# Moving a broadcast head gain from VectorE tables to one GpSimd multiply per item

### Which function is being tuned?

```python
def rms_norm(x, g):
    x32 = x.astype(jnp.float32)
    y = x32 * lax.rsqrt(jnp.mean(x32 * x32, axis=-1, keepdims=True) + NORM_EPS)
    return (y * g.astype(jnp.float32)).astype(x.dtype)

def partial_rope(x, cos, sin):          # first 16 of 64 dims of a head
    ...
    rot = jnp.concatenate([x1 * c - x2 * s, x2 * c + x1 * s], axis=-1).astype(x.dtype)
    return jnp.concatenate([rot, x[..., ROT_DIM:]], axis=-1)

aq, ak, av, iq, ik, iw, bq, bk, bv = jnp.split(proj, SPLIT_OFFSETS, axis=-1)
aq = partial_rope(rms_norm(aq.reshape(b, s, A_HEADS, A_HEAD_DIM), g_qa[layer]), cos, sin)
ak = partial_rope(rms_norm(ak, g_ka[layer])[:, :, None], cos, sin)[:, :, 0]
iq = partial_rope(iq.reshape(b, s, IDX_HEADS, IDX_DIM), cos, sin)      # no gain
ik = partial_rope(rms_norm(ik, g_idx_k[layer])[:, :, None], cos, sin)[:, :, 0]
...
q1 = partial_rope(rms_norm(bq[:, :, :, 0], g_qb[layer]), cos, sin)     # q2 likewise
k1 = partial_rope(rms_norm(bk[:, :, :, 0], g_kb[layer]), cos, sin)     # k2 likewise
```

### What was edited?

The normalisation's gain is a vector of 64 per kind of head. Before, it was dealt with on DVE in two ways. For the queries (aq, bq) it was folded beforehand: its part for the rotated dimensions into tables of cosines and sines (`gtab`), the rest into the gain of the keys that they meet; so a query item had one multiply (by the root). A key item (kvi, bk) had two, the second by its gain. Now every normalised item has one multiply by the root on DVE and one by its gain on GpSimd, in the whole head, ahead of the rotation, which waits for a new semaphore `gained`; the tables and their making are gone. There are 16 normalised items, four each of kvi, aq, bq and bk.

```diff
--- before.py
+++ after.py
@@ -300,7 +300,6 @@
         cyc = place("cyc", [P, T, HALF], F32)
         cosr = place("cosr", [P, T, ROT], F32)
         sinr = place("sinr", [P, T, ROT], F32)
-        gtab = place("gtab", [P, 2, 2, T, ROT], F32, offset=at["free"])
         selm = place("selm", [P, T, E], F32, offset=at["free"])
         one_t = place("one_t", [P, TOPE, E], F32, offset=at["free"] + 512)
         lamv = place("lamv", [P, 4, HD], F32)
@@ -378,6 +377,7 @@
         summed = sem("summed")
         rooted = sem("rooted")
         scaled = sem("scaled")
+        gained = sem("gained")
         roped = sem("roped")
         heads_hi = sem("heads_hi")
         heads_lo = sem("heads_lo")
@@ -512,15 +512,8 @@
         def gain_of(u):
             if name_of(u) == "kvi":
                 return gh[:, 3:5, :]
-            return gh[:, 2:3, :].to_broadcast([P, 8, HD])
-
-        def rope_tables(u):
-
-            t = ITEMS[u][1]
-            if name_of(u) in ("aq", "bq"):
-                n = ("aq", "bq").index(name_of(u))
-                return gtab[:, n, 0, t, :], gtab[:, n, 1, t, :]
-            return cosr[:, t, :], sinr[:, t, :]
+            n = {"aq": 0, "bq": 1, "bk": 2}[name_of(u)]
+            return gh[:, n:n + 1, :].to_broadcast([P, 8, HD])
 
         def wait_raw(eng, u):
 
@@ -771,6 +764,11 @@
                     if st[1] == POOL_SPLITS[0]:
                         pool.wait_ge(w_lo, st[1])
                     split_w_lo(pool, st[1])
+                elif st[0] == "norm" and st[1] in NORMED:
+                    u = st[1]
+                    _, view = heads_of(u)
+                    pool.wait_ge(scaled, NORMED.index(u) + 1)
+                    pool.tensor_tensor(view, view, gain_of(u), ALU.mult).then_inc(gained, 1)
                 elif st[0] == "sums" and st[1] in NORMED:
                     u = st[1]
                     n, _ = heads_of(u)
@@ -1182,29 +1180,25 @@
                     k = NORMED.index(u)
                     n, view = heads_of(u)
                     dve.wait_ge(rooted, k + 1)
-                    ins = dve.tensor_tensor(view, view, rstd[:, k % 4, 0:n].unsqueeze(2).to_broadcast([P, n, HD]),
-                                            ALU.mult)
-                    if is_key(u):
-                        link(ins)
-                        ins = dve.tensor_tensor(view, view, gain_of(u), ALU.mult)
-                    ins.then_inc(scaled, 1)
+                    dve.tensor_tensor(view, view, rstd[:, k % 4, 0:n].unsqueeze(2).to_broadcast([P, n, HD]),
+                                      ALU.mult).then_inc(scaled, 1)
                 elif kind == "rope":
                     u = st[1]
+                    t = ITEMS[u][1]
                     n, view = heads_of(u)
                     if u in NORMED:
-                        dve.wait_ge(scaled, NORMED.index(u) + 1)
+                        dve.wait_ge(gained, NORMED.index(u) + 1)
                     else:
                         dve.wait_ge(raw_ok, u + 1)
 
                     def over_heads(table):
                         return table.unsqueeze(1).to_broadcast([P, n, table.shape[-1]])
 
-                    cos_, sin_ = rope_tables(u)
-                    dve.tensor_tensor(rp[:, 0, 0:n, :], view[:, :, 0:ROT], over_heads(cos_), ALU.mult)
+                    dve.tensor_tensor(rp[:, 0, 0:n, :], view[:, :, 0:ROT], over_heads(cosr[:, t, :]), ALU.mult)
                     dve.tensor_tensor(rp[:, 1, 0:n, 0:HALF], view[:, :, HALF:ROT],
-                                      over_heads(sin_[:, 0:HALF]), ALU.mult)
+                                      over_heads(sinr[:, t, 0:HALF]), ALU.mult)
                     link(dve.tensor_tensor(rp[:, 1, 0:n, HALF:ROT], view[:, :, 0:HALF],
-                                           over_heads(sin_[:, HALF:ROT]), ALU.mult))
+                                           over_heads(sinr[:, t, HALF:ROT]), ALU.mult))
                     dve.tensor_tensor(view[:, :, 0:ROT], rp[:, 0, 0:n, :], rp[:, 1, 0:n, :], ALU.add) \
                        .then_inc(roped, 1)
                 elif kind == "split_heads":
@@ -1320,19 +1314,8 @@
                     link(dve.tensor_tensor(lams[:, 4:5], lams[:, 1:2], lams[:, 0:1], ALU.subtract))
                     link(dve.tensor_scalar(lams[:, 4:5], lams[:, 4:5], -LAM_INIT, None, ALU.add))
                     dve.wait_ge(sines, 2)
-                    link(dve.tensor_scalar(sinr[:, :, 0:HALF], sinr[:, :, HALF:ROT], -1.0, None, ALU.mult))
+                    dve.tensor_scalar(sinr[:, :, 0:HALF], sinr[:, :, HALF:ROT], -1.0, None, ALU.mult)
                     link(dve.tensor_copy(cosr[:, :, HALF:ROT], cosr[:, :, 0:HALF]))
-                    for n in range(2):
-                        def over_rows(g):
-                            return g.unsqueeze(1).to_broadcast([P, T, g.shape[-1]])
-
-                        dve.tensor_tensor(gtab[:, n, 0], cosr, over_rows(gh[:, n, 0:ROT]), ALU.mult)
-                        dve.tensor_tensor(gtab[:, n, 1, :, 0:HALF], sinr[:, :, 0:HALF],
-                                          over_rows(gh[:, n, HALF:ROT]), ALU.mult)
-                        dve.tensor_tensor(gtab[:, n, 1, :, HALF:ROT], sinr[:, :, HALF:ROT],
-                                          over_rows(gh[:, n, 0:HALF]), ALU.mult)
-                        keys = gh[:, (4, 2)[n], ROT:HD]
-                        link(dve.tensor_tensor(keys, keys, gh[:, n, ROT:HD], ALU.mult))
                     dve.wait_ge(gfcol_in, 16)
                     dve.tensor_tensor(wrt, wrt, gfcol.unsqueeze(2).to_broadcast([P, KD, E]), ALU.mult) \
                        .then_inc(wrt_ok, 1)
```

### What did one profiled run look like?

The page is one execution under the profiler, slowest core; times in us unless marked ns, Lnnn a source line. Parts: engine busy times, 40 slices in busy tenths (PEclk is TensorE's granted clock), DMA queues, the critical chain, the costliest instruction groups (busy, mean ns, idle before and its releaser), DMA issues.

```text
span 1570.9 us, 18692 instructions
## 1 busy us (share of the span) xinstructions
PE 1473.0 (94%) x7095; PEld 1212.8 (77%) x7098; DVE 1308.0 (83%) x1290; ACT 1104.2 (70%) x1188; POOL 280.0 (18%) x144
## 2 busy tenths in 40 slices
PE   6898668997889999999999999999999999999996
PEld 5777557776668888888888888888888888888885
DVE  5668856544879999999999999989999999998994
ACT  5554463444577788887787778888778778888773
POOL 1534101001111112111121112111112111211101
PEclk9999868898899999999999999999999999999998
DMA  6322020007899999999999999999999999999991
GB/s 189 99 58 65 0 79 30 27 28 273 285 309 360 369 367 371 365 376 373 366 375 369 356 370 369 370 373 371 369 371 372 371 349 374 362 370 362 380 365 34
DMA packets 99244, 448.66 MB, mean 286 GB/s; under 512 B 18368, under 2 KB 19520, under 8 KB 66304
## 3 DMA queue, kind: packets, MB, share of 16 engines
q1 hardware_dynamic: 87264, 428.39, 70.7%
q0 software_dynamic: 9792, 18.90, 5.0%
q10 hardware_dynamic: 2080, 0.01, 0.1%
HBM read 440.95 MB, written 23.07 MB: 295 GB/s over the span
## 4 chain that ended last, share of the span: by engine, by line
PE 85%; DVE 9%; ACT 3%; issue 2%; DMA 0%; POOL 0%; SPq 0%; POOLq 0%; ACTq 0%; DVEq 0%
PE ps L1755 67%; PE ps L1547 2%; PE ps L1549 2%; PE ps L1548 2%; PE ps L1554 2%; PE ps L1765 2%; PE ps L1724 2%; PE ps L1716 2%; PE ps L1635 1%; DVE work L1246 1%; DVE top L1245 1%; ACT W L877 1%; DVE nmax L1259 1%; DMA xs<-in_x_dram 0%; PE ps L1613 0%
## 5 line engine op out<-in xcount | busy, mean ns | idle before, releaser
L660 DVE TENSOR_TENSOR whl<-wraw,whl 128x2048 fp32r<-128x2048 f32 x384 | 865.7, 2289 | 88.5 <-ACT whl L655 84.5
L655 ACT ACTIVATE whl<-wraw 128x2048 fp32r<-128x2048 f32 x384 | 733.0, 1918 | 207.8 <-PE ps L1755 207.6
L1755 PE MATMUL ps<-whl,xT 128*128 128x512 f32 x3120 | 733.9, 393 | 3.0 <-DVE xT L1455 1.7
L1755 PEld LDWEIGHTS ps<-whl,xT 128*128 128x128 f32 x3120 | 583.4, 189 | 124.4 <-issue 2.4
L1755 PE MATMUL ps<-whl,aT 128*128 128x512 f32 x1488 | 346.8, 392 | 0.0
L1755 PEld LDWEIGHTS ps<-whl,aT 128*128 128x128 f32 x1488 | 276.9, 188 | 57.1 <-DVE whl L660 0.3
L823 POOL DMA_INDIRECT out_dram<-ysb,idx x32 | 99.7, 3117 | 451.7 <-ACT ysb L1081 451.7
L814 POOL DMA_INDIRECT xg<-h_rows,idx x32 | 89.4, 2793 | 473.8 <-DVE idx L1443 454.4
L1547 PE MATMUL ps<-W,HT 128*128 128x512 f32 (+1 forms) x184 | 70.9, 385 | 1.7 <-DVE HT L1154 1.7
L951 ACT ACTIVATE raw<-ps,nmax 128x256 f32<-128x256 f32 (+2 forms) x48 | 27.9, 581 | 59.8 <-DVE nmax L1259 59.8
L1549 PE MATMUL ps<-W,HT 128*128 128x512 f32 (+1 forms) x184 | 69.3, 376 | 0.0
(11 more groups left out here) (240 smaller groups left out, 1408.2 us busy)
## 6 DMA issues: line engine op xcount, KB each, us to landing
wraw<-in_w_gu_dram SPq DMA_DIRECT2D x256, 1024.0 KB, 8.0
wraw<-in_w_down_dram SPq DMA_DIRECT2D x128, 1024.0 KB, 7.3
WR<-in_w_in_dram SPq DMA_DIRECT2D x20, 512.0 KB, 3.6
WR<-in_w_o_dram SPq DMA_DIRECT2D x8, 512.0 KB, 3.7
xs<-in_x_dram SPq DMA_DIRECT2D x4, 512.0 KB, 6.3
WR<-in_x_dram SPq DMA_DIRECT2D x4, 512.0 KB, 4.4
out_dram<-WR SPq DMA_DIRECT2D x4, 512.0 KB, 2.6
h_rows<-WR SPq DMA_DIRECT2D x4, 512.0 KB, 2.9
```

The lines of the kernel that those rows point to most:

```text
L655: act.activation(whl[:, n % HL, 0, :], wraw[n % RAW], ACT.Copy).then_inc(chunk_hi, 1)
L660: eng.tensor_tensor(whl[:, n % HL, 1, :], wraw[n % RAW], whl[:, n % HL, 0, :].bitcast(F32), ALU.subtract).then_inc(chunk_lo, 1)
L1755: ins = pe.matmul(bank, a[x_][j], w[:, b, j, 512 * q:512 * q + 512], start=c == NG and j == 0 and n == 0, stop=last and j == nj - 1 and n ...
```

### How fast was the old version?

| what | value |
|---|---|
| median of 3 runs | 1577.19 us (1572.72 to 1577.61) |
| the profiled execution | 1572.72 us, its span 1570.9 us |
| PE busy | 1473.0 us, 94% |
| DVE busy | 1308.0 us, 83% |
| ACT busy | 1104.2 us, 70% |
| POOL busy | 280.0 us, 18% |
| granted clock, mean | 0.966 of full |

### What happened to the run time?

The kernel now needs 0.8% more time.

The changed kernel took 1586.92 us (median of 4 runs, 1585.97 to 1589.15), the kernel before 1576.16 us beside it: 10.8 us or 0.8% slower (ratio 1.008, 95% interval 1.0061 to 1.0098). Its profiled execution has a span of 1582.1 us, against 1570.9 us.

A forecast was written before the change was run, and what follows sets the result against it. DVE, busiest in the bq stretch (28.0 of 32 us), was taken to delay the end. Terms +3.4 (bq), +0.6 (bk) and +1.8 (aq, kvi) gave +5.8 us, less some slack +5: 1582 us, range 1575 to 1588.

The forecast's parts named there:

- the work taken off DVE: Making of the tables, nearly nothing, and the keys' gain multiplies, 0.69 us for each bk item.
- The step that failed: bq steps: rotation begins 0.85 us later in each of four, +3.4 us; no weight piece counted there.
- the wait for the gain multiply: bq step: 0.69 + 1.27 us and two hand-overs of 0.15 us, 2.26 us against 1.41 before the rotation.
- The same step, in aq: aq steps: weight piece behind the gain multiply delays DVE's small operation and the rotation by 0.3 to 0.8 us; +1.5 us.
- worst case: bq stretch: PE's granted clock, 0.95 there, falls when PE waits longer; matmuls get slower, towards 1588 us.
- The bk steps: bk steps: rotation's wait replaces the second multiply, 2.26 against 2.10 us; +0.15 us each, +0.6 us.
- The kvi steps: kvi steps: pushed weight piece delays the rotation; +0.3 us where PE waits for the heads, an estimate.
- the tables' making: Early on DVE: eight operations of at most 0.22 us removed, where PE has work enough; nearly nothing.
- Slack: PE and ACT: some of the +5.8 us sum is lost in their slack, so +5.
- The other side: Slack of PE or ACT swallows the waits; only the removed 2.8 us of bk multiplies count; 1575 us.

The follow-up runs named there:

- the gain on DVE: Changed kernel with the gain multiply of all 16 items on DVE behind the multiply by the root, none on GpSimd, tables still gone: 1577.14 us, ratio 1.0021.

### Why was the prediction right in its direction and too small in its size?

**The main cause.** In most of these steps GpSimd also makes the low part of one piece of weights, a subtraction of 128x1024 that takes 2.4 us. The change puts GpSimd's gain multiply ahead of it, so that the piece runs just when DVE rotates the heads, and a DVE operation of 0.3 us then takes 2.4 to 2.5 us, until the piece is done. That happens in two aq and two bq items. With the gain multiply left on GpSimd and only that piece moved behind the point where DVE has made the low part of the item's heads, the kernel took 1578.5 us, 3.0 above the kernel before, where the changed kernel was 10.8 above. With nothing but the piece made late in the old kernel it took 1582.5 us, 7.0 above. The two parts, 3.0 and 7.0 us, come to 10.0 of the 10.8 us. Each is known to about 3 us only (95% intervals of -0.5 to 5.0 and 3.5 to 9.5 us), so that they add up so well is in part luck; at the first bk item of the profiled executions they are 5.1 and 6.6 us of 12.9.

**Direction.** I forecast slower, 1582 us, in a range from 1575 to 1588; it was 1586.9, so the loss was about twice the one forecast. That the work taken off DVE was small and that the rotation would begin later because of GpSimd was right.

**The step that failed: where the piece falls in the bq steps.** For each of the four bq steps I counted the wait for the gain multiply, 0.85 us, and nothing else, and wrote of pieces of weights only for kvi and aq. The wait was about well sized: it measured 0.67 us in the two bq steps without a piece. In its form it is a hold too: DVE's small operation, the one that adds the epsilon to the sums, took 0.77 us instead of 0.17 and ended with the gain multiply, and the rotation began at once. But the first two bq steps have a piece, and grew by 2.23 and 2.85 us. The traces of the kernel before had it, POOL's and, below, DVE's:

```profile
135.55 2.40 POOL L483 TENSOR_TENSOR W<-WR,W 128x1024 fp32r<-128x1024 f32 x1
...
142.39 2.38 POOL L483 TENSOR_TENSOR W<-WR,W 128x1024 fp32r<-128x1024 f32 x1 [1.37 <-ACT W L877]
```

```profile
137.26 1.25 DVE L1185 TENSOR_TENSOR raw<-raw,rstd 128x512 f32<-128x512 f32 x1
...
145.17 0.69 DVE L1185 TENSOR_TENSOR raw<-raw,rstd 128x512 f32<-128x512 f32 x1
```

The second piece ended before the multiply by the root began, during the top-k rounds. The first ran until 137.95 us, and the multiply beside it took 1.25 us instead of 0.69: already there a piece held DVE. I did not ask where the pieces would be once GpSimd's own order put the gain multiply ahead of them. The bq stage cost 6.4 us instead of 3.4.

**The same step, in aq.** I had seen that DVE's small operation is held until the piece is done, and added 0.3 to 0.8 us for a piece pushed later, 1.5 us in all. But a piece pushed past that small operation falls on the rotation. In the first two aq items my size held, the rotation began 0.1 to 0.8 us later; in the last two its first operation took 2.47 and 2.42 us where it had taken 0.28 and 0.29. In the last one, where DVE has nothing to do before the rotation, the 1.40 us wait for the gain multiply came on top. From there to the first bq item the kernel lost 5.7 us (+0.8 to +6.5). From the first aq item to the first bq item it was 6.7 us, where I had counted 1.5: the larger of the two misses.

**The clock, named only as a worst case and in the wrong stretch.** I put it behind the 135 us mark. It cost at 104 to 111 us, as a consequence of the late rotation: PE had waited 4.2 us for ACT, which had waited 7.0 us (before, 3.5) for the end of the rotation on DVE, and PE's granted clock was 0.54 in 104 to 110 us and 0.50 from 105 to 111, the lower of its two levels (1.2 of 2.4 GHz). Before, PE waited 0.7 us at that place and the clock was 1.00. At the same place in the other kernels it was 1.4 us of wait and 1.00 with the gain on DVE, 2.9 us and 0.72 with the piece alone made late, 3.2 us and 0.72 with the piece moved out of the way. Its share in the 5.7 us can be read from PE's timelines. From the end of this wait to the first score matmul of the next item PE ran the same matmuls without another wait: 7.16 us before (102.21 to 109.37), 9.43 us in the changed kernel (106.49 to 115.92). So about 2.3 us came with the low clock, and 3.5 us with the later restart.

In the stretch that I had named, 135 to 167 us, the clock fell too, from 0.95 to 0.89, but the growth of the first two bq steps is accounted for without it: from the multiply by the root to the end of the rotation DVE took 5.08 and 5.16 us where it had taken 2.87 and 2.31, and the differences, 2.21 and 2.85 us, are those of the steps.

**The holding.** The piece held DVE's two-input multiplies on SBUF (2.4 instead of 0.28 us) and its tensor_scalar on SBUF (1.82 instead of 0.17 us), but not tensor_reduce (0.68 us with and without). The Trainium skill, page "SBUF — State Buffer", section "Who interferes with whom", says that DVE and GpSimd share a pair of ports under an exclusive lock, that a DVE instruction with two SBUF inputs contends with a GpSimd instruction that reads SBUF, that one in a two-port mode does too, and that `tensor_reduce` doesn't on this chip. The trace agrees, by the figures just given; that the tensor_scalar ran in such a mode is inferred from its being held. What it costs depends on the schedule: with the piece beside the top-k rounds, a bq step took no longer than one without a piece (8.04 us).

**The small terms.** The bk steps were expected at +0.15 us each and measured -0.04 (9.34 against 9.38): the multiply that left DVE and the wait that came are the same size there. The kvi steps, expected at +0.3 us in all, and the tables' making (eight operations of up to 0.23 us) together gave -0.2 us at the first aq item. Slack was counted at 0.8 us; of the peak of 12.9 us, 1.7 were given back by the end of the profiled execution (11.2).

**The other side** that I named, that slack in PE and ACT swallows the waits and the time ends at 1575 us, didn't come: DVE had no slack in the bq steps, so that what held it there moved everything behind it, and the difference of 12.9 us at the first bk item was still 12.2 us at the routing.

What stays open: no run held PE's clock up, so the 2.3 us put down to it in the stretch behind the last aq item are a reading of one trace and not an experiment.

### What carries over to other kernels?

Work given to an engine off the critical path doesn't only have to fit in its idle time; it also moves what that engine already does, in its program's order. Before costing such a move, write down what GpSimd runs next, when that will now start, and which DVE operation it will meet: here that was an operation held for up to 2.4 us per meeting, where the obvious cost, the wait for the gain multiply, was 0.7 us. And a producer and its consumer on one engine, with the multiply between them, cost all but the same (8.10 us a step) as the round trip (8.04 us), so in these steps the move had next to nothing to win in the first place.

### What did the runs show of the hardware?

- An instruction of DVE can be held in the middle of a run without any semaphore: with only the piece made late in the old kernel, the second of two neighbouring operations of the rotation started as usual at 99.93 us and ended 2.41 us later, when GpSimd's 128x1024 subtraction did. In the profile this is no idle time; it is counted as busy time of DVE, so "DVE busy" rose in the changed kernel (1315.8 against 1308.0 us) though it had less to do. A duration that is far above its group's usual one is the sign to look for.
- Which DVE operation meets the piece decides what it costs: with the piece moved behind the item's low part, DVE's max and replace rounds in the bq steps ran beside it at their usual lengths (0.56 and 0.54 us), while in the last aq item it met a tensor_scalar of scores, which took 2.39 us instead of 0.42.
- One wait of PE of 4.2 us cost more than itself: the matmuls behind it ran at a clock of 0.50 until 111 us, and took 9.43 us where the same ones had taken 7.16 us.
